# RWKV layer of a two-layer decoder trunk: first diagonal blocks inverted beside the V products, head norm of three chunks inside the scan

## The edit

What it does, by part:

- **R stage**: DVE's running sums move there, ahead of the mixing for the gate, written into sigma in place; the two differences become the bias of the exponentials on ACT (`keep["up"]`, `keep["down"]`). Each block's exponentials are nine, of 128 columns and one of four, where there were three of 512. ACT takes over the scaling of V's mix.
- **K stage**: the key sum of block b - 1 is issued in the middle of group b. DVE does `key_inverse(b)` and then `products(b)`; ACT the root of b - 1 and its exponentials, before it goes to the next group. Bonus sums start in the K stage. PSUM: five banks for groups.
- **V stage**: the 256 small matmul instructions of batch 0 follow V's fourth group; ACT copies V's groups only after all exponentials, and the blocks after V's fifth group; DVE eliminates batch 0 beside V's rest and the gate products.
- **Scan**: the first step's inverse is interleaved with the transposes; the second batch's columns are cut into pieces of 2, 6, 2, 5, 6, 2, 5 and 3. Head norm, bonus and gate of chunks 0, 1 and 2 are laid into steps 4 to 7 on DVE, ACT and POOL (class `HeadNorm`). SP loads the norm's weights after step 3's x64 and the two halves of w_o after the last update and the last RB scores.
- **Output**: only chunk 3 is normalised; the transposes of chunks 0 and 1 come first; DVE's order is `residual(m)`, then `norm.evacuate(m - 1)`.
- `recycle_semaphores` moves from ahead of the layer to between projections and scan.

```diff
-    BANKS, SUM, BONUS = 6, 6, 7
+    BANKS, SUM, BONUS = 5, 6, 7
+    DIAG = (5, 6)
+    EXPS = 2 * NT + 1
...
+                    if n == 4 and between is not None:
+                        key_sums(between)
...
+                      between=b - 1 if b else None)
+                if b >= 3:
+                    bonus(b - 3)
...
+                if n in (0, 2, 3):
+                    bonus(KD - 3 + (0, None, 1, 2)[n])
+                if n == 3:
+                    pe.wait_ge(s_k2, 2 * KD)
+                    pe.wait_ge(s_out, 2 * KD)
+                    first.products(sigma, ag, 0, DIAG)
...
+            def decays(b):
+                pinv, pt = tmp["pinv"][:, b % 2], tmp["pt"][:, b % 2]
+                if b >= 2:
+                    act.wait_ge(s_out, 2 * (b - 1))
+                    act.wait_ge(s_k2, 2 * (b - 1))
+                for m in range(NT):
+                    at = slice(b * NT + m, b * NT + m + 1)
+                    nc.scalar.activation(pinv[:, m, :], sigma[:, b, m * P:(m + 1) * P], ACT.Exp, bias=keep["up"][:, at], scale=-LOG_DECAY).then_inc(s_p, 1)
+                for m in range(NT):
+                    at = slice(b * NT + m, b * NT + m + 1)
+                    nc.scalar.activation(pt[:, m, 1:], sigma[:, b, m * P:(m + 1) * P], ACT.Exp, bias=keep["down"][:, at], scale=LOG_DECAY).then_inc(s_p, 1)
+                nc.scalar.activation(pt[:, :, 0:1], keep["mid"][:, b, :].unsqueeze(2), ACT.Exp, scale=-LOG_DECAY).then_inc(s_p, 1)
...
+                if b == 1:
+                    act.wait_ge(s_d, 4)
+                    act.wait_ge(s_xj, KD * 6)
                 if b:
                     key_root(b - 1)
+                    decays(b - 1)
...
+            for n in range(2 * NT):
+                half, m = divmod(n, NT)
+                evacuate(V0_ + n, v[:, m, half * HALF:(half + 1) * HALF], ACT.Copy)
+                if n == NT:
+                    first.evacuate(act, DIAG)
...
+            def sums():
+                for b in range(KD):
+                    dve.wait_ge(s_ev, UP + 2 * b + 1)
+                    for m in range(NT):
+                        part = sigma[:, b, m * P:(m + 1) * P]
+                        ch.add(nc.vector.tensor_tensor_scan(part, ones, part, 0.0, ALU.mult, ALU.add))
+                ch.wait()
+                by_chunk = sigma.rearrange("p b (m n) -> p b m n", m=NT)
+                ch.link(nc.vector.tensor_copy(keep["mid"].unsqueeze(3), by_chunk[:, :, :, MID:MID + 1]))
+                flat = lambda ap: ap.rearrange("p b m -> p (b m)")
+                nc.vector.tensor_tensor(keep["end"].unsqueeze(3), by_chunk[:, :, :, P - 1:P], keep["mid"].unsqueeze(3), ALU.subtract).then_inc(s_d, 1)
...
+                key_inverse(b)
+                products(b)
...
+            first.begin(dve)
+            for c0 in range(B32 - 1):
+                first.eliminate(c0)
+            first.finish(0)
...
+            sp.wait_ge(s_x6, 4)
+            sp.wait_ge(s_set, 24)
+            for i, name in enumerate(("lnw", "lnb")):
+                sp.dma_start(u[name], wide(a["lnx"][i:i + 1, :], P, D)).then_inc(s_ln, 16)
+            sp.wait_ge(s_up, 2 * (NT - 1))
+            sp.dma_start(wo_ring[0], wo[:, :, 0:HALF]).then_inc(s_w[0], 16)
+            sp.wait_ge(s_sc, 3 * len(steps) - 1)
+            sp.dma_start(wo_ring[1], wo[:, :, HALF:D]).then_inc(s_w[1], 16)
...
+            lower(0)
+            rows(0, 4)
+            x32(0)
+            rows(4, 8)
+            m32(0)
+            rows(8, 12)
+            x64(0)
+            rows(12, 16)
+            second.products(sigma, ag, 1, DIAG)
...
+                if it == 5:
+                    normed.deviation(act, 0)
+                    normed.deviation(act, 1)
+                if it == 7:
+                    normed.deviation(act, 2)
...
+            early[4], middle[4], late[4] = [(n.sums, 0)], [(n.centre, 0), (n.sums, 1)], [(n.variance, 0), (n.centre, 1)]
+            early[5], middle[5], late[5] = [(n.variance, 1)], [(n.scale, 0), (n.weigh, 0), (n.shift, 0)], [(n.bonus, 0), (n.gate, 0), (n.scale, 1)]
+            early[6], middle[6], late[6] = [(n.weigh, 1)], [(n.shift, 1), (n.bonus, 1), (n.gate, 1)], [(n.sums, 2), (n.centre, 2)]
+            early[7], middle[7], late[7] = [(n.variance, 2)], [(n.scale, 2), (n.weigh, 2), (n.shift, 2)], [(n.bonus, 2), (n.gate, 2)]
...
                 masked(it, RB)
+                if it in (1, 2):
+                    some(2)
+                normalise(early.get(it, ()))
                 masked(it, RK)
                 if it == 0:
-                    dve.wait_ge(s_solved, 2)
-                    begin(1)
-                if it < len(spread):
-                    for c0 in spread[it]:
-                        eliminate(c0)
-                if it == len(spread) - 1:
-                    finish(1)
+                    second.begin(dve)
+                    some(2)
+                if it in (1, 2):
+                    some(5)
+                normalise(middle.get(it, ()))
                 if m + 1 < NT:
                     new_state(it)
                 if it + 1 < len(steps):
                     masked(it + 1, AK)
+                if it < 2:
+                    some(6)
+                if it == 2:
+                    some(B)
+                    second.finish(1)
+                normalise(late.get(it, ()))
...
+                if it == 5:
+                    pool.wait_ge(s_set, 6 * it + 6)
+                    normed.squares(pool, 0)
+                    normed.squares(pool, 1)
+                    pool.wait_ge(normed.s_bv, 2)
+            pool.wait_ge(s_set, 6 * len(steps))
+            normed.squares(pool, 2)
...
+            transposes(0)
+            transposes(1)
+            for m in range(NT):
+                products(m)
                 if m:
                     norm.transposes(pe, m - 1)
-            norm.transposes(pe, NT - 1)
+                if m + 2 < NT:
+                    transposes(m + 2)
+            norm.transposes(pe, LAST)
...
+            evacuate(0)
+            evacuate(1)
+            normed.deviation(act, LAST)
+            for m in range(NT):
+                if m + 2 < NT:
+                    if m:
+                        norm.root(act, m - 1)
+                        norm.scale(act, m - 1)
+                    evacuate(m + 2)
+            for m in range(NT - 3, NT):
+                norm.root(act, m)
+                norm.scale(act, m)
...
+            for part in (normed.sums, normed.centre, normed.variance, normed.scale, normed.weigh, normed.shift, normed.bonus, normed.gate):
+                part(LAST)
             for m in range(NT):
-                finish(m)
-                if m + 1 < NT:
-                    centre(m + 1)
-                    variance(m + 1)
-                if m >= 2:
-                    norm.evacuate(dve, m - 2)
+                residual(m)
                 if m:
-                    residual(m - 1)
-            norm.evacuate(dve, NT - 2)
-            residual(NT - 1)
-            norm.evacuate(dve, NT - 1)
+                    norm.evacuate(dve, m - 1)
+            norm.evacuate(dve, LAST)
```

More of the change, by code:

```diff
@@ L1388, in _, with group @@
         def _(pe):
-            def group(i, rows, pairs):
+            def group(i, rows, pairs, between=None):
                 if i >= BANKS:
@@ L1530, in _ @@
                     continue
+                if j == 3:
+                    sums()
                 dve.wait_ge(s_pe, last_use[j - 2] + 1)
-                for b in range(KD):
-                    col = which * KD + b
-                    dst = xj[j % 2][:, b, :]
-                    ch.add(nc.vector.tensor_scalar(dst, ut[:, b, :], one[:, col:col + 1], None, ALU.mult))
-                ch.wait()
+                if j < 5:
+                    for b in range(KD):
+                        col = which * KD + b
+                        dst = xj[j % 2][:, b, :]
+                        ch.add(nc.vector.tensor_scalar(dst, ut[:, b, :], one[:, col:col + 1], None, ALU.mult))
+                    ch.wait()
                 for b in range(KD):
@@ L1603, in _, with __init__, products, evacuate @@
                 ch.link(nc.gpsimd.tensor_tensor(ag[:, b, :], ag[:, b, :], kkn[:, b, :], ALU.mult))
                 nc.gpsimd.tensor_tensor(ag[:, b, :], ag[:, b, :], pinv, ALU.mult).then_inc(s_out, 1)
-def rwkv_scan_phase(t, sigma, ag, r, k, v, btok, ktok, u, state, keep):
+B32 = 32
+class Diagonal:
+    def __init__(self, t, tag, u):
+        self.t, self.u = t, u
+        self.s_product, self.s_evacuated = t.semaphore(f"{tag}_diagonal"), t.semaphore(f"{tag}_diagonal_evacuated")
+        self.s_step, self.s_solved = t.semaphore(f"{tag}_elimination"), t.semaphore(f"{tag}_solved")
+        self.turned, self.solved = (u[n].rearrange("p (c n) -> p c n", c=B32) for n in ("turned", "solved"))
+    def products(self, sigma, ag, batch, banks):
+        t = self.t
+        for m2 in range(2):
+            for b in range(KD):
+                at = (m2 * KD + b) * B32
```

(38 more changed lines are left out.)

328 lines of the change are left out of this document (149 added, 179 removed).

## The program it belongs to

```python
r = xr @ w_r;  k = xk @ w_k;  v = xv @ w_v
decay = jnp.exp(-jnp.exp(w_log));  a = jax.nn.sigmoid(a0 + (xa @ a1) @ a2)
g = jax.nn.sigmoid(xg @ g1) @ g2
kk = (k * k_k) / norm_per_head;  k = k * (1.0 + (a - 1.0) * k_a)
def step(state, inp):                       # one token
    sa = jnp.einsum('bhij,bhj->bhi', state, -kk)
    state = state * decay + sa[..., None] * (kk * a)[:, :, None, :] + v[..., None] * k[:, :, None, :]
    return state, jnp.einsum('bhij,bhj->bhi', state, r)
y = (y - mean) * lax.rsqrt(var + RWKV_LN_EPS) * lnx_w + lnx_b      # per head
y = y + jnp.sum(r * k * r_k, axis=-1, keepdims=True) * v
return (y * g) @ w_o
```

## The kernel as it stood

| what | us |
|---|---|
| median of 3 runs (1807.19 to 1816.1) | 1808.53 |
| profiled execution, its own time | 1810.63 |
| its span, first to last instruction | 1808.8 |
| PE busy (matmuls) | 1588.1, 88% |
| DVE busy | 631.3, 35% |
| ACT busy | 353.4, 20% |
| POOL busy | 194.1, 11% |

### Its profile

The page is one execution under the profiler, slowest core; times in us unless marked ns, Lnnn a source line. Parts: engine busy times, 40 slices in busy tenths (PEclk is TensorE's granted clock), DMA queues, the critical chain, the costliest instruction groups (busy, mean ns, idle before and its releaser), DMA issues. The chain is left out here.

```text
span 1808.8 us, 24935 instructions
## 1 busy us (share of the span) xinstructions
PE 1588.1 (88%) x10512; PEld 796.0 (44%) x10512; DVE 631.3 (35%) x1151; ACT 353.4 (20%) x636; POOL 194.1 (11%) x218
## 2 busy tenths in 40 slices
PE   6999999877996899999489998769995958999992
PEld 3444444656443333333234444568894423333330
DVE  4313000365005311211461577754325643122124
ACT  1012111234001111111350222321231111111111
POOL 0000000042000100100200004310111101001002
PEclk9999999989998899999699998866896979999996
DMA  4334331020114899998332110000003048999975
GB/s 174 139 118 161 139 128 47 1 94 1 46 47 187 339 424 427 428 419 328 128 140 93 47 47 23 2 1 1 2 2 116 24 170 346 424 427 427 426 310 186
DMA packets 59857, 316.02 MB, mean 175 GB/s; under 512 B 5136, under 2 KB 5264, under 8 KB 47120
## 3 DMA queue, kind: packets, MB, share of 16 engines
q1 hardware_dynamic: 40912, 262.68, 36.0%
q0 software_dynamic: 10992, 38.28, 5.5%
q10 hardware_dynamic: 7888, 14.13, 2.2%
HBM read 307.21 MB, written 33.03 MB: 188 GB/s over the span
## 5 line engine op out<-in xcount | busy, mean ns | idle before, releaser
L1106 PE MATMUL bank<-arena 128*32 128x512 f32 x3072 | 334.7, 595 | 1.7 <-DVE arena L1229 1.7
L437 PE MATMUL bank<-arena 128*128 128x512 f32 x512 | 222.1, 592 | 0.0
L1106 PEld LDWEIGHTS bank<-arena 128*32 128x32 f32 x3072 | 100.1, 110 | 232.8 <-issue 232.8
L1394 PE MATMUL bank<-arena 128*128 128x512 f32 (+1 forms) x448 | 194.1, 606 | 1.4 <-ACT arena L1483 1.4
L1135 PE MATMUL bank<-arena 128*32 128x512 f32 x1536 | 171.4, 594 | 0.0
L1291 DVE TENSOR_TENSOR arena<-arena,bank 64x512 f32<-64x512 f32 x48 | 33.1, 691 | 384.2 <-ACT arena L1160 384.2
L437 PEld LDWEIGHTS bank<-arena 128*128 128x128 f32 x512 | 96.3, 190 | 117.5 <-issue 117.5
L1311 POOL DMA_INDIRECT arena<-token_rows,index x60 | 56.9, 948 | 736.3 <-DVE index L1225 724.1
L1394 PEld LDWEIGHTS bank<-arena 128*128 128x128 f32 (+1 forms) x448 | 84.5, 194 | 105.8 <-issue 101.6
L904 PE MATMUL bank<-arena 128*128 128x512 f32 x256 | 110.5, 593 | 1.8 <-ACT arena L920 1.8
L1135 PEld LDWEIGHTS bank<-arena 128*32 128x32 f32 x1536 | 46.6, 110 | 97.1 <-issue 95.7
(11 more groups left out here) (333 smaller groups left out, 1844.8 us busy)
## 6 DMA issues: line engine op xcount, KB each, us to landing
arena<-in_moe_w SPq DMA_DIRECT2D x108, 2048.0 KB
arena<-in_w_in_e SPq DMA_DIRECT2D x11, 2048.0 KB, 9.1
slot_rows<-zero POOLq DMA_DIRECT2D x27, 512.0 KB, 5.7
slot_rows<-arena ACTq DMA_DIRECT2D x64, 192.0 KB, 13.3
arena<-in_w_out_e SPq DMA_DIRECT2D x4, 2048.0 KB, 8.6
token_rows<-arena SPq DMA_DIRECT2D x8, 512.0 KB, 2.6
arena<-in_rw_wr SPq DMA_DIRECT2D x2, 2048.0 KB, 12.8
arena<-in_rw_wk SPq DMA_DIRECT2D x2, 2048.0 KB, 7.9
```

Source lines behind the costliest of these rows:

```text
L437: mm = nc.tensor.matmul(bank[:, 0:width], ut[:, kk, m * P:(m + 1) * P], w[:, kk, 0:width], start=kk == 0, stop=kk == KD - 1)
L1106: mm = nc.tensor.matmul(bank[H[s]][band * BAND:(band + 1) * BAND, :], b["xt"][:, s, kk, half, e * BAND:(e + 1) * BAND], b["w13"][:, k, ban ...
L1394: mm = nc.tensor.matmul(t.bank[i % BANKS][0:rows, :], left, right, start=n == 0, stop=n == len(pairs) - 1)
```

## Measured

Faster: a run takes 3.9% less time than it did.

| what | before | changed |
|---|---|---|
| median, us | 1810.4 (4 runs) | 1741.15 (4 runs, 1739.66 to 1742.22) |
| ratio, 95% interval | | 0.961 (0.959 to 0.964) |
| profiled execution, its own time | 1810.63 | 1739.66 |
| mean granted clock of PE | 0.918 | 0.947 |

The forecast was 1750 with a range of 1733 to 1773. The change gained 69 us, or 71.0 from one profiled execution to the other, where the sum said 59.3. First the stages, as windows with the columns of the earlier trace rows: the V stage up to the scan's first matmul, the head of the scan, steps 0 to 3, step 7 up to the output block, the two transposes ahead of the first output product, and from there to the last product's end.

The account below looks back on a forecast made before the run. PE was taken to lose time to DVE's first inverse, late masks with half clock after them, and the head norm; 18.7 + 30.4 - 1.5 + 11.7 = 59.3 off 1810.6, less 2, gave about 1750 us, range 1733 to 1773.

Parts of the forecast that it names:

- rival 2: K stage: POOL holds DVE or ACT's turns come late, 1.05 us a block over six blocks, 1757; chance 0.08.
- The burst: V stage: 256 small diagonal products of the first batch after V3, from 1103.7, taking 4.8 us, ending 1108.5.
- 18.7: Head of the scan: gain in us, 17.7 from step 0 starting at 1173.2 and 1 from the barrier's old place.
- 81.0: Scan steps 0 to 3: forecast time in us against 111.4, a gain of 30.4, with elimination cut into pieces.
- at half before, and I take that again: Scan step 0: assumed to start at half clock again, taking 24.2 us busy and 0.2 of waiting.
- rival 1: Scan step 0 starts at full clock and takes 17.7 us, 6.7 less, total 1743; chance 0.16.
- -1.5 taken: Steps 4 to 7: 1.5 us loss charged because POOL's norm work can hold DVE's mask, bounds 0 and -8.
- rival 3: Scan: late masks drop some steps to half clock, 7.3 us each, 1757 to 1765 or up to 1779; chance 0.14.
- 11.7 taken: Output: forecast gain in us, bounds 9 and 17, with the first product at 4.0 against 20.2 into the block.
- two products at 2 more each: Output: two products slowed after idle times near 3 us, put in the sum as -4.5 us.
- not 16.4: Output: product 0 was forecast to keep its cold time of 16.4 us.
- The 4.2 between products 1, 2 and 3: Output: forecast gaps of 4.2 us instead of 2.65, twice, as products wait for banks; net -2.2 us.

Follow-up runs that it names:

- first_bare: Changed kernel with the first batch's elimination (transpose, 31 columns, two transposes on DVE) put back at the scan's start; 1768.0 us, 26.9 more than the changed kernel.
- old_cuts: Changed kernel with the second batch's elimination back at its earlier places, in one piece each in steps 0, 1 and 2; 1771.6 us, 30.5 more.
- before_cuts: Kernel before, with only the second batch's elimination cut into the smaller pieces at the changed kernel's places; 1779.9 us against 1809.2, ratio 0.983.
- the late masks: Changed kernel with 2, 3 or 5 repeated reductions on DVE ahead of step 5's first mask; 1739.3 to 1752.6, 1750.3 and 1751.6 us.
- best: Changed kernel with norm transposes on banks 0 to 3, first scores inside the second burst, and the gate's load one group later; 1725.5 us, ratio 0.953.
- norm_out: Changed kernel with head norm, bonus and gate of all four chunks back in the output phase, early weight loads kept; 1760.3 us, 19.2 more.
- gate_load_later: Changed kernel with the 1 MB load of the gate's output weights issued one V group later; 1737.2 us, 3.9 less.
- K = 3: Changed kernel with three repeated reductions on DVE ahead of step 5's first mask; 1750.3 us.
- K = 5: Changed kernel with five repeated reductions on DVE ahead of step 5's first mask; 1751.6 us.

## Afterwards

### Why the prediction was right, and where its sum was not

**K and V stage: right.** A block was to take 9.85 us on DVE; the key sums are 9.66 apart (1063.54 and 1073.20 in PE's timeline), and DVE's maximum stayed at 0.68 (the one at 1043.40 with a POOL product running beside it), so rival 2 did not occur. The Trainium skill (SBUF — State Buffer, Who interferes with whom) agrees with this: a DVE instruction with at most one SBUF input, outside the two-port modes, isn't held by GpSimd. ACT's load took 1.28 and the root started 0.01 after it. The 2.66 us with a drain that the Trainium skill (ScalarE: Activation LUTs, What ACT_TABLE_LOAD costs) gives for a switch are not seen here, as in the rows before. The burst began 2.9 us earlier than worked out (1100.8 against 1103.7) and took 6.6 instead of 4.8: two misses that partly cancel (its end 1107.4 against 1108.5). The inverse was to run from 1119.1 to 1148.3 and ran from 1118.4 to 1147.7.

**Head: right, with misses that cancel.** 19.7 gained against 18.7, but 2.4 of the 19.7 came from ahead of the layer, so the change gave 17.3: the V stage with the block change behind it ended later than worked out (the head starts at 1150.2, where 1149.8 less the 2.4 and the 1.0 for the barrier would be 1146.4), and PE's chain took 21.0 instead of 23.4, mostly because three of its four groups of transposes and the first scores ran at full clock. `first_bare` shows that this is the inverse and that nothing else hides it.

**Steps 0 to 3: right mechanism, 2.9 us too small.** 78.1 against 81.0. The step that failed is "at half before, and I take that again" for step 0: it started at full clock (its first sixteen products took 2.00 us, as in steps 1 and later), fell inside the step and took 22.05, between the forecast (24.4) and rival 1 (17.7). Steps 1 to 3 came out within 0.2 us each. That a wait drops the clock, on which 21 of the 30 us rest, was an inference from averages of steps; `old_cuts`, `before_cuts` and the late masks show it for waits of 2.3 us and more. It is not the only way down: see step 0 in `best`.

**Steps 4 to 7: the charge was too high, and the gain is the clock's.** -1.5 taken, +1.0 measured. Steps 4, 5 and 6 take 19.17, 19.17 and 18.09 us, before 19.17, 19.16 and 18.02: the norm's pieces cost under 0.1. The 1.0 is step 7. In both kernels PE waits 1.39 us there for a mask, within the step; before, the clock fell 2 us later, in this execution it did not. PE's timeline, before and changed:

```profile
1368.16 0.49 PE L1779 MATMUL bank<-zero,arena 128*128 128x128 f32 x2 [1.39 <-DVE arena L1908]
...
1371.47 3.62 PE L1787 MATMUL bank<-arena 128*128 128x64 f32 x16
```
```profile
1315.23 0.49 PE L1938 MATMUL bank<-zero,arena 128*128 128x128 f32 x2 [1.39 <-DVE arena L2056]
...
1317.96 1.95 PE L1946 MATMUL bank<-arena 128*128 128x64 f32 x16
```

The same wait stands in all 14 traces of this case, with the norm in the scan or without; the clock fell before the step's last products were done in nine of them and not in the other five. So rival 3 stood close by: a wait of 1.39 us can bring the clock down, and that it did not here is luck.

**Output: the mis-sized term.** 11.7 taken, 19.3 measured, 7.6 more. The sum had a slip of 0.5: two products at 2 more each are 4.0, not 4.5. The first product began 1.8 us into the block, not 4.0, because 16 transposes at full clock take 1.9 (2.2 us). This part is luck too: in the nine other traces with this order and the early loads it began after 2.4 to 3.4 us, the clock having fallen ahead of it or in it. Product 0 took 14.00, not 16.4 (2.4): it was taken cold from a row before whose 20 us of standing had gone with the change; in those nine traces it takes 13.9 to 15.0. Of two slow products there was one, 1.7 slow instead of 4 in two (2.3). The 4.2 between products 1, 2 and 3 was right (4.1 and 3.9 from end to start). Those three and the slip make 7.4 of the 7.6. I moved the work but kept the clock that the removed wait had caused.

**Second MoE: not foreseen.** -2.3 through the clock. In 11 of the 14 traces of this case its first matmuls behind the router run at half clock for 7 us and more; in the kernel before, `norm_out` and `first_bare` the clock is full within their first 4 us, with the same waits ahead of them. What decides it stays open.

### What to carry to other kernels

Price a wait on PE in a dense row of small matmuls by what follows it and not by its length: here 2.3 us cost 8.5, and a wait of 1.4 us left the clock up in some traces and brought it down in others. One profiled execution doesn't tell which; compare the traces of several runs. So cut side work on another engine into pieces that fit between two masks before looking for less work, and when a change takes a wait away, work out the stage behind it again with the other clock. A transfer and the work that used to cover it have to move together.

### What was not expected of the hardware

- PE stops inside a burst of 256 matmuls of 64x32 with nothing to wait for: after 198 of them in the V stage, for 3.8 to 4.2 us in the ten traces with a 1 MB load beside it and 2.0 and 2.3 with the load moved (`gate_load_later`, `best`); after 162 at the scan's head, for 1.8 to 2.5. Cut in two by sixteen larger matmuls, the second burst had one stop of 0.7 or 0.5. That the load and the stop share a path is argued, not shown.
- In the scan the clock was still at full when work began again after the shorter waits and fell some 2 us into the work (1.39 us ahead of step 0 of the changed kernel, 2.34 ahead of step 5 with K = 3); behind 4.85 us (K = 5) it was at half at once. It came back after 9 to 16 us of small matmuls at half, without a break between them. After the 1.39 us within step 7 it fell in nine of 14 traces; after a wait of 1.1 us, by the times, probably in two of four executions.
